# Cross-attention of a hybrid encoder layer: scores of a head pair in one group of four matmuls, value and ones matmuls 32 columns wide

**Profile.** One profiled execution on the slowest core, in us unless ns is written; L12 is line 12 of the kernel. 1 busy time (PEld: TensorE's weight loads), 2 busy tenths in 40 slices (PEclk: granted clock), 3 DMA queues, 4 the chain that ended last, 5 costly groups with the idle time before them and its releaser, 6 DMA issues.

```text
span 488.5 us, 8158 instructions; the slowest of 8 cores (485.8 to 488.5 us)
## 1 busy us (share of the span) xinstructions
PE 465.2 (95%) x2319; PEld 208.4 (43%) x2319; DVE 334.2 (68%) x501; ACT 271.0 (55%) x529; POOL 35.0 (7%) x85
## 2 busy tenths in 40 slices
PE   2689989999999999999999999999999999999995
PEld 2344644434444344443444344443444344443442
DVE  3521488698878478873898477873898557752986
ACT  5454686675644665456643756446744743447343
POOL 3920010010001000000001000000001000000000
PEclk9999999999999999999999999999999999999998
DMA  7999999528129711881139511791139211411124
GB/s 195 219 162 182 175 171 258 216 45 257 46 87 214 259 46 43 203 270 53 78 90 239 190 43 44 157 313 48 44 107 199 84 44 45 165 51 43 44 87 172
DMA packets 45133, 65.85 MB, mean 135 GB/s; under 512 B 27817, under 2 KB 31010, under 8 KB 45090
## 3 DMA queue, kind: packets, MB, share of 16 engines
q1 hardware_dynamic: 39680, 56.40, 37.8%
q0 software_dynamic: 5360, 8.91, 12.2%
q10 hardware_dynamic: 50, 0.01, 0.0%
HBM read 51.16 MB, written 16.78 MB: 139 GB/s over the span
## 4 chain that ended last, share of the span: by engine, by line
PE 83%; DMA 6%; DVE 4%; issue 3%; ACT 2%; POOL 1%; DVEq 0%; SPq 0%; ACTq 0%; POOLq 0%
PE ps_all L352 55%; PE ps_all L453 21%; DMA w_in_sb<-w_in 4%; PE ps_all L418 2%; PE ps_all L430 2%; DMA xin<-x 1%; PE ps_all L436 1%; DVE ta L890 1%; DVE ta L884 1%; POOL w_in_sb L1036 1%; PE ps_all L462 1%; DVE ta L878 1%; DVE tpost L913 1%; ACT xr L664 0%; PE ps_all L375 0%
## 5 line engine op out<-in xcount | busy, mean ns | idle before, releaser
L352 PE MATMUL ps_all<-xT,w_in_sb 128*128 128x512 bf16 x1352 | 302.8, 379 | 0.2 <-DVE xT L807 0.2
L352 PEld LDWEIGHTS ps_all<-xT,w_in_sb 128*128 128x128 bf16 x1352 | 129.1, 98 | 161.0 <-issue 15.2
L453 PE MATMUL ps_all<-w_out_sb,YT 128*128 128x512 bf16 x496 | 111.5, 379 | 0.8 <-DVE tpost L913 0.8
L913 DVE SCALAR_TENSOR_TENSOR tpost<-ps_all,rstd_y,postw_bc 128x1024 f32<-128x1024 f32 x28 | 35.9, 1282 | 69.7 <-ACT rstd_y L527 69.6
L453 PEld LDWEIGHTS ps_all<-w_out_sb,YT 128*128 128x128 bf16 x496 | 47.9, 98 | 59.6 <-issue 3.0
L519 ACT ACTIVATE junk<-ps_all 128x1024 bf16<-128x1024 f32 (+1 forms) x33 | 32.9, 997 | 68.8 <-PE ps_all L453 68.3
L854 DVE SCALAR_TENSOR_TENSOR sB<-sA,wcol 128x525 f32<-128x525 f32 (+1 forms) x48 | 36.5, 760 | 5.4 <-DVE sA L850 0.5
L519 ACT ACTIVATE junk<-xin 128x1024 bf16<-128x1024 f32 x32 | 33.7, 1054 | 11.4 <-DMA xin<-x 10.2
L918 DVE TENSOR_TENSOR xr<-tpost,xr 128x1024 f32<-128x1024 f32 x28 | 34.3, 1225 | 5.0 <-DVE tpost L913 4.7
L514 ACT ACTIVATE E<-ps_all 128x512 bf16<-128x512 f32 x64 | 34.9, 607 | 0.0
L800 DVE TENSOR_SCALAR hb<-xin,rstd_in 128x1024 bf16<-128x1024 f32 x32 | 22.7, 758 | 15.1 <-ACT rstd_in L527 15.1
(11 more groups left out here) (96 smaller groups left out, 372.1 us busy)
## 6 DMA issues: line engine op xcount, KB each, us to landing
xin<-x SPq DMA_DIRECT2D x32, 512.0 KB, 8.3
xr<-x SPq DMA_DIRECT2D x28, 512.0 KB, 11.2
out<-xr SPq DMA_DIRECT2D x28, 512.0 KB, 2.7
w_in_sb<-w_in POOLq DMA_DIRECT2D x8, 288.0 KB, 44.3
w_in_sb<-w_in POOLq DMA_DIRECT2D x8, 224.0 KB, 15.1
w_in_sb<-w_in POOLq DMA_DIRECT2D x8, 192.0 KB, 25.0
out<-xin SPq DMA_DIRECT2D x3, 512.0 KB, 2.6
w_out_sb<-w_out POOLq DMA_DIRECT2D x5, 256.0 KB, 61.2
```

Of the source, the lines that this page charges most:

```text
L352: ins = e.matmul(ps[:, b, :], lhsT=weights(name, kb), rhs=xT[c % 2][:, kb, :], start=(kb == 0), stop=(kb == KB - 1))
L453: ins = e.matmul(ps[:, b + half, :], lhsT=YT[c % 2][:, kb, i * 128:(i + 1) * 128], rhs=w_out_sb[:, kb, half * 512:(half + 1) * 512], start ...
L913: e.scalar_tensor_tensor(out=tpost[:].rearrange("p (a f) -> p a f", a=2), in0=ps[:, b:b + 2, :], scalar=rstd_y[:, i:i + 1], in1=postw_bc[: ...
```

**Starting point.**

| | before |
|---|---|
| median of 3 runs | 490.73 us (490.06 to 491.33) |
| span of the profiled execution, slowest core | 488.5 us (all cores 485.8 to 488.5) |
| TensorE (PE) busy | 465.2 us, 95% of the span |
| VectorE (DVE) busy | 334.2 us, 68% |
| ScalarE (ACT) busy | 271.0 us, 55% |
| granted TensorE clock, mean of core 0 | 0.997 |
| matmuls of the scores | 64, 12.9 us |
| matmuls with the values / with the ones | 64, 10.0 us / 64, 9.6 us |

**Reference program.**

```python
h = rmsnorm(x, pre_w)
xc, bg, cg, gc, xp, gp, q, ga = split(h @ w_in)        # 384 each, q and ga 256
y_conv = bg * short_conv_causal(cg * xc, conv_w)        # 3 taps
y_pool = multiscale_pool(xp, pool_w, pool_scale)        # windows 2, 4, 8, 16
k, v   = split(rmsnorm(mem, mem_w) @ w_kv)              # 256 memory tokens
scores = einsum('bshd,bmhd->bhsm', qh, kh) * 64 ** -0.5 # 4 heads of 64
y_att  = einsum('bhsm,bmhd->bshd', softmax(scores), vh)
y = concat(y_conv * silu(gc), y_pool * silu(gp), y_att * silu(ga)) @ w_out
out = x + rmsnorm(y, post_w)
```

**Change tried.**

- The scores of a head pair, before two stages of two matmuls (one half of the memory tokens each) with an input block of other features between them, become one stage of four matmuls into four banks. The two heads of a pair use different 64 rows of the array.
- The values and the ones become 32 columns wide. Each of the four heads owns 32 output partitions, so the sums of all four heads fit in one bank (one reciprocal for each chunk, before two), and each head's 64 output features are made in two passes q of 32: feature 2m+q of a head lies at position m of pass q. Gate weights are read at stride two, values are copied at stride two, and the last 256 rows of w_out are loaded with the same interleaving, in one DMA.
- For each chunk the matmuls with values and ones go from 16 (64 columns, in two stages) to 24 (32 columns, in one stage), ones first. The stages around them are reordered, and the order on ScalarE and VectorE follows.

```diff
@@ stages: a chunk c >= 2
-        order += [("s", c, 0, 0), ("in", "xc0", c), ("s", c, 0, 1), ("in", "xc1", c)]
-        order += [("s", c, 1, 0), ("in", "xc2", c), ("s", c, 1, 1), ("y", c - 1, 1)]
-        order += [("attn", c, 0), ("in", "cg0", c), ("attn", c, 1), ("in", "cg1", c), ("in", "cg2", c)]
+        order += [("s", c, 0), ("in", "xc0", c), ("in", "xc1", c), ("s", c, 1), ("in", "xc2", c)]
+        order += [("in", "cg0", c), ("y", c - 1, 1), ("attn", c), ("in", "cg1", c), ("in", "cg2", c)]
@@ TensorE
+                if kind == "ga":
+                    return w_in_sb[:, kb, COL["ga"]:COL["ga"] + 256].rearrange("p (m q) -> p q m", q=2)[:, j, :]
-            def scores(c, p, mb):
...
-                for i in range(2):
-                    b = take(("s", c, (p * 2 + i) * 2 + mb))
-                    e.matmul(ps[:, b, :], lhsT=kT[i * 64:(i + 1) * 64, p, mb * 128:(mb + 1) * 128],
-                             rhs=qb[c % 2][i * 64:(i + 1) * 64, p, :], start=True, stop=True).then_inc(s_fill[b])
+            def scores(c, p):
+                if c == 0:
+                    read_out(("k", p))
+                read_out(("in", "q%d" % p, c))
+                bs = [take(("s", c, 4 * p + n)) for n in range(4)]
+                for mb in range(2):
+                    for i in range(2):
+                        b = bs[2 * i + mb]
+                        e.matmul(ps[:, b, :], lhsT=kT[i * 64:(i + 1) * 64, p, mb * 128:(mb + 1) * 128],
+                                 rhs=qb[c % 2][i * 64:(i + 1) * 64, p, :], start=True, stop=True).then_inc(s_fill[b])
-            def attn_out(c, p):
-                bo = take(("o", c, p))
...
+            def attn_out(c):
+                bd = take(("d", c))
+                for mb in range(2):
+                    for h in range(4):
+                        read_out(("s", c, h * 2 + mb))
+                for mb in range(2):
+                    for h in range(4):
+                        ins = e.matmul(ps[h * 32:(h + 1) * 32, bd, :], lhsT=ones_b[:], rhs=E[:, h * 2 + mb, :],
+                                       start=(mb == 0), stop=(mb == 1))
+                ins.then_inc(s_fill[bd])
...
+                for q in range(2):
+                    bo = take(("o", c, q))
                     for mb in range(2):
...
+                        for h in range(4):
+                            a = q * 128 + h * 32
+                            ins = e.matmul(ps[h * 32:(h + 1) * 32, bo, :], lhsT=v_sb[:, mb, a:a + 32],
+                                           rhs=E[:, h * 2 + mb, :], start=(mb == 0), stop=(mb == 1))
+                    ins.then_inc(s_fill[bo])
@@ ScalarE
-            def recip(c, p):
+            def recip(c):
                 if c > 0:
-                    e.wait_ge(s_yta, 2 * (c - 1) + p + 1)
-                evacuate(("d", c, p), R[p][:], AF.Ln)
-                read_out(("d", c, p))
-                e.activation(out=R[p][:], in_=R[p][:], func=AF.Exp, scale=-1.0).then_inc(s_rec)
+                    e.wait_ge(s_yta, 2 * c)
+                evacuate(("d", c), R[1][:], AF.Ln)
+                read_out(("d", c))
+                e.activation(out=R[1][:], in_=R[1][:], func=AF.Exp, scale=-1.0).then_inc(s_rec)
...
                 exp_table()
+                exps(c, 0)
+                conv_in(c, 0)
                 post_norm(c - 1, 0)
-                exps(c, 0, 0)
-                conv_in(c, 0)
-                exps(c, 0, 1)
                 conv_in(c, 1)
-                exps(c, 1, 0)
+                exps(c, 1)
                 conv_in(c, 2)
-                exps(c, 1, 1)
                 post_norm(c - 1, 1)
-                recip(c, 0)
-                recip(c, 1)
+                recip(c)
@@ VectorE
+            def attn_out(c):
                 yt_free(c)
...
+                e.wait_ge(s_rec, c + 1)
+                for q in range(2):
+                    b = filled(("o", c, q))
+                    e.tensor_tensor(out=R[q][:], in0=ps[:, b, :], in1=R[1][:], op=ALU.mult).then_inc(s_read[b])
+                for q in range(2):
+                    read_out(("o", c, q))
+                    read_out(("in", "ga%d" % q, c))
+                    e.tensor_tensor(out=YT[c % 2][:, 6 + q, :], in0=R[q][:], in1=sga[c % 2][q][:], op=ALU.mult).then_inc(s_yta)
@@ loads
+            e.dma_start(out=w_out_sb[:, 6:8, :], in_=wout_d[768:1024, :].rearrange("(p q) c -> p q c", q=2)).then_inc(s_wout[6], 16)
-            for kb in [6, 7, 0, 1, 2]:
+            for kb in [0, 1, 2]:
```

More of the change, by code:

```diff
@@ L43, in stages @@
     order += [("in", "xp1", 1), ("in", "gc2", 1), ("in", "xp2", 1)]
-    order += [("s", 0, 0, 0), ("in", "xc0", 0), ("s", 0, 0, 1), ("in", "xc1", 0), ("s", 0, 1, 0), ("in", "xc2", 0)]
-    order += [("s", 0, 1, 1), ("in", "cg0", 0), ("attn", 0, 0), ("in", "cg1", 0), ("attn", 0, 1), ("in", "cg2", 0)]
+    order += [("s", 0, 0), ("in", "xc0", 0), ("in", "xc1", 0), ("s", 0, 1), ("in", "xc2", 0)]
+    order += [("in", "cg0", 0), ("attn", 0), ("in", "cg1", 0), ("in", "cg2", 0)]
     order += blocks("bg", 3, 0)
-    order += [("s", 1, 0, 0), ("in", "xc0", 1), ("s", 1, 0, 1), ("in", "xc1", 1), ("s", 1, 1, 0), ("in", "xc2", 1)]
-    order += [("s", 1, 1, 1), ("in", "cg0", 1), ("y", 0, 0), ("in", "cg1", 1), ("attn", 1, 0), ("in", "cg2", 1)]
-    order += [("attn", 1, 1), ("y", 0, 1), ("in", "bg0", 1), ("in", "bg1", 1), ("in", "bg2", 1), ("y", 0, 2)]
+    order += [("s", 1, 0), ("in", "xc0", 1), ("in", "xc1", 1), ("s", 1, 1), ("in", "xc2", 1)]
+    order += [("in", "cg0", 1), ("y", 0, 0), ("in", "cg1", 1), ("attn", 1), ("in", "cg2", 1)]
+    order += [("y", 0, 1), ("in", "bg0", 1), ("in", "bg1", 1), ("in", "bg2", 1), ("y", 0, 2)]
     for c in range(2, nch):
@@ L125, in psum_plan @@
             for i in range(2):
-                take(("s", s[1], (s[2] * 2 + i) * 2 + s[3]))
+                for mb in range(2):
+                    take(("s", s[1], (s[2] * 2 + i) * 2 + mb))
         elif s[0] == "attn":
-            take(("o", s[1], s[2]))
-            take(("d", s[1], s[2]))
+            take(("d", s[1]))
+            take(("o", s[1], 0))
+            take(("o", s[1], 1))
         elif s[0] == "y":
@@ L173, in build_nc @@
         ident_f = sb("ident_f", [32, 32], F32)
-        ones_b = sb("ones_b", [128, 64], BF16)
+        ones_b = sb("ones_b", [128, 32], BF16)
         eps_col = sb("eps_col", [128, 1], F32)
@@ L240, in build_nc @@
         s_poolw = sem("poolw_loaded")
-        s_wout = [sem("wout%d_loaded" % kb) for kb in range(KB)]
+        s_wout = {kb: sem("wout%d_loaded" % kb) for kb in (0, 1, 2, 3, 6)}
         s_params = sem("params_loaded")
@@ L421, in attn_out @@
-            def attn_out(c, p):
-                bo = take(("o", c, p))
-                if c == 0 and p == 0:
+            def scores(c, p):
[8 more added lines that the diff above has]
+                                 rhs=qb[c % 2][i * 64:(i + 1) * 64, p, :], start=True, stop=True).then_inc(s_fill[b])
@@ L442, in out_proj @@
                 for n, kb in enumerate([3, 4, 5, 6, 7, 0, 1, 2]):
-                    if c == 0 and i == 0 and kb not in (4, 5):
+                    if c == 0 and i == 0 and kb not in (4, 5, 7):
                         e.wait_ge(s_wout[kb], 16)
@@ L488, in _ @@
                 elif s[0] == "s":
-                    scores(s[1], s[2], s[3])
+                    scores(s[1], s[2])
                 elif s[0] == "attn":
                     e.wait_ge(s_const, 1)
-                    attn_out(s[1], s[2])
+                    attn_out(s[1])
                 elif s == ("y", NCH - 1, 3):
@@ L601, in query, with exps @@
                 evacuate(("in", "q%d" % p, c), qb[c % 2][:, p, :], AF.Copy)
[L603 to L608, removed]
-            def recip(c, p):
+            def exps(c, p):
+                if p == 0:
+                    filled(("v", 1) if c == 0 else ("o", c - 1, 1))
+                for mb in range(2):
+                    for i in range(2):
+                        ei = (p * 2 + i) * 2 + mb
+                        evacuate(("s", c, ei), E[:, ei, :], AF.Exp, scale=0.125)
+            def recip(c):
                 if c > 0:
-                    e.wait_ge(s_yta, 2 * (c - 1) + p + 1)
-                evacuate(("d", c, p), R[p][:], AF.Ln)
-                read_out(("d", c, p))
-                e.activation(out=R[p][:], in_=R[p][:], func=AF.Exp, scale=-1.0).then_inc(s_rec)
+                    e.wait_ge(s_yta, 2 * c)
+                evacuate(("d", c), R[1][:], AF.Ln)
+                read_out(("d", c))
+                e.activation(out=R[1][:], in_=R[1][:], func=AF.Exp, scale=-1.0).then_inc(s_rec)
             def exp_table():
@@ L672, in _ @@
                 b = filled(("v", mb))
-                e.activation(out=v_sb[:, mb, :], in_=ps[:, b, 0:256], func=AF.Copy).then_inc(s_read[b])
+                e.activation(out=v_sb[:, mb, :].rearrange("p (q m) -> p m q", q=2),
+                             in_=ps[:, b, 0:256].rearrange("p (m q) -> p m q", q=2), func=AF.Copy).then_inc(s_read[b])
```

(31 more changed lines are left out.)

**Outcome.** Change in run time: -1.7%.

| | before | after |
|---|---|---|
| median time | 491.03 us (490.06 to 491.34, 4 runs) | 482.62 us (482.01 to 483.59, 4 runs) |
| ratio of after to before | | 0.983, 95% interval 0.9805 to 0.9855 |
| span of the profiled execution | 488.5 us | 480.5 us |
| PE / DVE / ACT busy | 465.2 / 334.2 / 271.0 us | 454.9 / 332.9 / 260.9 us |
| scores, values, ones matmuls: busy | 12.9, 10.0, 9.6 us | 9.7, 8.3, 4.9 us |

A forecast was written before the change was run, and what follows sets the result against it. TensorE was taken to bound the kernel. Savings of 0.43 us on scores and 0.35 to 0.68 on values and ones made 0.78 to 1.1 a chunk, 6 to 9 over eight chunks: 482.8 us, range 480.2 to 486.8.

The forecast's parts named there:

- ScalarE's shorter work: ScalarE in each chunk: it loses 1.2 us of reciprocals, which the forecast's sum of TensorE savings did not count.
- TensorE sets the time where the change acts: Steady stretch: TensorE busy for all 53.00 us, so its time taken out of a chunk comes off the end nearly whole.
- A group of four scores costs two slots and one pair of shape changes: Scores: two groups of four cost 1.29 us a chunk where four pairs cost 1.72, which removes 0.43.
- Four tiles of 32 columns run side by side: Values and ones: 24 narrow matmuls fill six slots, 1.50 us a chunk, removing 0.68, or 0.35 at some 80% overlap.
- the eight matmuls of an attention stage fill four to five slots: Old values and ones stage, 1.09 us: its eight matmuls fill four to five slots, because halves are issued before heads.
- Up to 1 us of new waits in the first two chunks: First two chunks, where ScalarE runs closer: taking four banks at once may add up to 1 us of waits.

**Why the prediction was right, and the term in it that was wrong.**

**The main cause.** TensorE's steady period fell by 1.17 us, from 55.77 to 54.60 us for each chunk, nearly all of it in two kinds of work that went away. A slot is the 0.216 us that a full matmul takes. Going from 64 to 32 columns, with four heads side by side instead of two, takes the values and ones from 16 matmuls in 8 slots to 24 matmuls in 6. With 64 columns put back in the changed kernel, the order of TensorE's stages kept and the second reciprocal back with them, the period rose from 54.60 to 55.04 us and the time from 482.6 to 486.3 us: 0.44 us a chunk against 2 x 0.216 = 0.43. The rest, 0.73 us a chunk, comes nearly all from fewer groups of another tile shape between full matmuls: six for each chunk before (four pairs of scores, two attention stages), three after. Each costs some 0.21 us on top of its slots. With the 64-column attention also cut into two stages again the period rose by another 0.23 us, to 55.27. From there to the kernel before, at 55.77, it is 0.50 us for two more groups of scores and the stage order that goes with them; twice 0.21 is 0.42. Of the 0.08 left, the trace of the kernel before shows 0.07 in one place: the matmul that opens cg2, the second of the two input blocks behind the last attention stage, starts 0.283 us after its predecessor instead of 0.216, and the stretch of sixteen around it takes 3.62 us in the chain where it takes 3.56 in the changed kernel. Before, in the chain and in the timeline:

```profile
285.68 3.62 PE ps_all L352 x16
```
```profile
286.59 0.68 DVE L900 TENSOR_TENSOR R<-ps_all,R 128x512 f32<-128x512 f32 x1
```

After, in the chain:

```profile
281.23 3.56 PE ps_all L355 x16
```

This is a wait for a PSUM bank. In the ring of six banks, cg2 gets the one that held the attention output of the first head pair, and the VectorE multiplication of the DVE row reads it out. It ends at 287.27 us and the matmul starts at 287.42; the same 0.15 us lie between the two in each of the six chunks behind the first two, on all eight cores. In the changed kernel the gap is gone. With 64 columns, two reciprocals and two attention stages, but the new order of stages, it is gone too, save in the last chunk. So the order removed it, and not ScalarE's shorter work.

**TensorE sets the time where the change acts: right.** It was busy for 53.00 of 53.00 us in a steady stretch before and after, at a granted clock of 1.00, and the steady saving reached the end: the six chunks behind the first two gave 7.0 us on the slowest core, 6 x 1.17. The busy time hides the wait of 0.07 above, as a matmul's record is 0.38 us long where the next one starts after 0.216. The forecast was 6 to 9 us, 482.8 for the time; 8.4 and 482.62 were measured. That the time fits to 0.2 us is in part luck: a steady chunk gave 1.17 us where 0.78 to 1.1 was forecast, since the wait of 0.07 for the bank was not in the sum, and the start gave less than its share: 2.0 us in the first two chunks instead of 2.3, and first scores that came 1.0 us later on the slowest core, 0.55 in the median.

**A group of four scores costs two slots and one pair of shape changes: right.** It was put at 1.29 us a chunk instead of 1.72; the timeline after gives 0.64 a group, 1.28. About 0.1 goes ahead of the group (the first matmul of another shape starts 0.31 us after a full one instead of 0.216) and 0.1 behind it. The Trainium skill, page "TensorEngine Tiling (Array Packing)", section "Key Properties", says that a change of tiling mode drains TensorE. The traces agree in that each change costs time, here about 0.1 us each way; they don't show a drain as such.

**Four tiles of 32 columns run side by side: right.** It was put at six slots and 0.2 us, 1.50 in all, with a lesser saving if the overlap reached only 80%; 1.50 was measured. In the changed kernel the distance from the first narrow matmul to the next full one is 281.16 - 279.75 = 1.41 us for 24 matmuls. The Trainium skill, page "TensorE: Matmul & The Clock Gate", section "Measured speedup vs the span model", gives 2.38 times for three 32-column tiles of 512. No run here has three; with four, each slot's matmuls start within 0.02 us of each other, the next four about 0.216 us later, and 24 matmuls cost 1.50 us with the shape changes where 24 slots would be 5.18. So in this stream nothing of the overlap is lost but the shape change.

**In the kernel before, the eight matmuls of an attention stage fill four to five slots, because both halves of a head are issued before the next head: wrong.** They filled exactly four. The 1.09 us are 4 x 0.216 and the 0.21 of two shape changes; the prediction had priced that 0.2 for the new stage and had hidden it, in the old one, in a fifth slot. The sum did not suffer, since it used the measured 1.09 as a whole. But the reason was false, and it would have promised a gain for a mere reordering of halves and heads. With the 32-column matmuls issued head by head, a head's two halves in a row, the kernel took 482.27 us at a period of 54.61 to 54.62: no difference. So a matmul that must follow another in the same columns didn't hold up those behind it that go to other columns. The distances in the trace of the kernel before told this beforehand: the first four matmuls of a stage took 282.26 - 281.80 = 0.46 us, which is two slots and not three.

**ScalarE's shorter work: rightly left out of the sum for the steady chunks.** The change took 1.2 us a chunk of reciprocals from ScalarE. With 1.7 us of unread logarithms added in each chunk, in the place of the dropped reciprocal, the period stayed at 54.60 us and the time was 484.04. Only the start-up felt it: the way from the first scores to the last grew by 1.9 us, 1.3 of them in one wait ahead of the second chunk's scores. So of the 8.4 us at most 1.9 hang on ScalarE's relief.

**Up to 1 us of new waits in the first two chunks: not needed.** In the changed kernel's stretch from 70 to 130 us PE waited for other engines only 0.7 us for the keys, as before, and a new 0.3 us for VectorE ahead of an output tile. A longer wait for VectorE ahead of a later output tile was there before (0.8 us, and 1.0 after). What is left of ScalarE's relief shows here: with 64 columns and two reciprocals back in this stage order, the scores of the second chunk waited 0.5 us in one stage and 1.3 in two.

**What to carry to other kernels.**

Price small matmuls by the distance between starts in the timeline, as slots plus a fixed cost for each group of another tile shape, and look for both: more heads side by side, and fewer, longer groups. Here the fewer groups gave more (some 0.65 us a chunk) than the narrower tiles (0.44), and need nothing but banks to write to. Look for the distance that is longer than 0.216 us between matmuls of one shape, too: a wait of 0.07 us for a bank showed neither in the busy time nor in the list of waits, and the order of stages removed it. Before one credits the order of issue, the starts of single matmuls show whether they overlap already.

**What the runs showed of the hardware.**

- Order within a stage of column tiles was free: 24 matmuls with two accumulating ones in a row for each head took the same six slots as with the heads alternating. If each had to wait for the start of the one before it, they would have filled some 13 slots, so starts seem not to follow program order between different columns; the records don't name the columns, so this is inferred.
- From the end of VectorE's read of a bank to the start of the matmul that waited for that bank it took 0.15 us (286.59 + 0.68 = 287.27 to 287.42 in the trace of the kernel before), and the same in the five other chunks behind the first two and on all eight cores.
- ScalarE's copy of the values got slower with its output interleaved (inner runs of two elements that lie 128 elements apart): 128x256 took 1312 and 1578 ns, against 383 and 384 for the plain copy in the kernel before. It happens twice in the run and no wait of TensorE came of it, but in a loop it would come again each time.
- From the first to the last scores all eight cores took the same time within 0.1 us (355.3 after, 365.4 before; the last scores also stand earlier in their chunk after), while their first scores started up to 3.7 us apart. The spread between cores goes with the loading of weights at the start: in the changed kernel TensorE waited 6.8 us for w_in, the weights of the input projection, on the core whose first scores came last (80.9 us) and 2.4 on the one where they came first (77.2). So a change of a few tenths of a per cent is read from the period of a chunk more surely than from the time.
